# Weights of a two-layer decoder trunk in one tensor in loading order, fetched in pairs of chunks into nine double slots

**Profiler page.** How to read it: one execution, slowest core, us unless ns; L and a number is a source line. 1 busy time by engine, 2 the same in 40 slices (tenths; PEclk the granted TensorE clock), 3 DMA queues, 4 the chain that set the end, 5 groups by cost and what they waited for, 6 DMA issues and landing times.

```text
span 477.5 us, 5928 instructions; the slowest of 8 cores (474.4 to 477.5 us)
## 1 busy us (share of the span) xinstructions
PE 385.5 (81%) x2248; PEld 179.9 (38%) x2248; DVE 62.7 (13%) x199; ACT 68.4 (14%) x187; POOL 14.7 (3%) x25
## 2 busy tenths in 40 slices
PE   2998999999968899999977777776665796675765
PEld 2822236999953523323321222122211532132212
DVE  1300000110388610000000100000001300000001
ACT  2100001200457231111200201010100111010101
POOL 1000000000055000000000000000000000000000
PEclk9999999999998578888888888899999899799899
DMA  7999999999999999999999999999999999999991
GB/s 219 316 339 345 340 340 330 320 336 338 345 345 338 338 336 330 345 340 343 334 342 340 339 345 340 339 336 333 327 343 346 343 346 342 332 338 334 333 332 50
DMA packets 24739, 156.28 MB, mean 327 GB/s; under 512 B 2764, under 2 KB 3788, under 8 KB 9992
## 3 DMA queue, kind: packets, MB, share of 16 engines
q1 hardware_dynamic: 24712, 155.90, 97.0%
HBM read 154.99 MB, written 0.91 MB: 327 GB/s over the span
## 4 chain that ended last, share of the span: by engine, by line
SPq 50%; DMA 21%; PE 20%; issue 4%; DVE 3%; ACT 2%; DVEq 0%; ACTq 0%
SPq L342 49%; PE psum L675 8%; PE psum L703 8%; DMA w_sb<-early_in 7%; DMA w_sb<-late_in 7%; DMA w_sb<-late_out 7%; ACT hidden_room_sb L530 2%; DVE taps_sum_sb L1006 1%; PE psum L623 1%; PE psum L648 1%; DVE taps_sum_sb L1001 0%; PE psum L772 0%; PE psum L767 0%; PE psum L605 0%; DVE norm_room_sb L911 0%
## 5 line engine op out<-in xcount | busy, mean ns | idle before, releaser
L703 PE MATMUL psum<-w_sb,norm_room_sb 128*64 128x512 f32 (+2 forms) x640 | 155.7, 628 | 35.3 <-DMA w_sb<-late_in 28.2
L703 PEld LDWEIGHTS psum<-w_sb,norm_room_sb 128*64 128x64 f32 x640 | 50.2, 151 | 131.9 <-issue 127.1
L703 PE MATMUL psum<-w_sb,hidden_room_sb 128*64 128x512 f32 x260 | 68.3, 651 | 25.3 <-DMA w_sb<-late_out 25.1
L648 PE MATMUL psum<-w_sb,norm_room_sb 128*32 128x512 f32 (+1 forms) x576 | 54.7, 523 | 3.2 <-DMA w_sb<-early_in 3.2
L703 PEld LDWEIGHTS psum<-w_sb,hidden_room_sb 128*64 128x64 f32 x260 | 19.4, 144 | 71.1 <-issue 71.0
L675 PE MATMUL psum<-hidden_room_sb,w_sb 128*128 128x96 f32 x352 | 39.7, 275 | 0.0
L675 PEld LDWEIGHTS psum<-hidden_room_sb,w_sb 128*128 128x128 f32 x352 | 39.5, 192 | 0.4 <-issue 0.4
L648 PEld LDWEIGHTS psum<-w_sb,norm_room_sb 128*32 128x32 f32 x576 | 19.2, 109 | 37.3 <-issue 34.1
L1068 DVE SCALAR_TENSOR_TENSOR w_sb<-psum,r_sb,norm_room_sb 128x512 f32<-128x512 f32 (+1 forms) x9 | 6.4, 706 | 161.0 <-PE psum L703 126.1
L623 PE MATMUL psum<-x_room_sb,w_sb 128*128 128x96 f32 x96 | 13.1, 300 | 9.1 <-DMA w_sb<-early_in 9.1
L563 ACT ACTIVATE norm_room_sb<-psum,r_sb 128x512 f32<-128x512 f32 (+1 forms) x9 | 5.9, 652 | 97.6 <-PE psum L703 97.6
(11 more groups left out here) (94 smaller groups left out, 132.2 us busy)
## 6 DMA issues: line engine op xcount, KB each, us to landing
w_sb<-late_in SPq DMA_DIRECT2D x48, 1024.0 KB, 34.0
w_sb<-late_out SPq DMA_DIRECT2D x31, 1024.0 KB, 31.2
w_sb<-early_in SPq DMA_DIRECT2D x21, 1024.0 KB, 30.4
w_sb<-late_in SPq DMA_DIRECT2D x24, 768.0 KB, 32.0
w_sb<-early_out SPq DMA_DIRECT2D x16, 704.0 KB, 26.6
w_sb<-mix_in SPq DMA_DIRECT2D x10, 1024.0 KB, 29.6
w_sb<-mix_out SPq DMA_DIRECT2D x4, 1024.0 KB, 33.3
w_sb<-late_out SPq DMA_DIRECT2D x3, 512.0 KB, 29.8
```

What stands on the lines that cost most here:

```text
L648: mm = pe.matmul(psum[s * GROUP:(s + 1) * GROUP, EARLY_BANK[t] + g, 0:2 * width], xn[:, k, g * GROUP:(g + 1) * GROUP], w[:, slot(c), at + ...
L703: mm = pe.matmul(psum[half_rows(h), b, 0:rhs[h].shape[-1]], lhs[h], rhs[h], start=start, stop=stop)
```

**Old kernel.**

| what | value |
|---|---|
| time, median of 3 (lowest to highest) | 476.39 us (476.07 to 477.07) |
| span of the profiled execution, slowest core | 477.5 us |
| spans of the 8 cores | 474.4 to 477.5 us |
| PE busy | 385.5 us (81%) |
| DVE, ACT, POOL busy | 62.7, 68.4, 14.7 us |
| queue of the weight loads, share of 16 engines | 97.0% |
| bytes moved, mean rate over the span | 156.28 MB, 327 GB/s |
| packets (under 8 KB) | 24,739 (9,992) |
| median of granted TensorE clock, die 0 and die 1 | 0.911, 0.911 |

**Reference program.**

```python
def rmsnorm(x, g):
    xf = x.astype(jnp.float32)
    y = xf * lax.rsqrt(jnp.mean(xf * xf, axis=-1, keepdims=True) + EPS)
    return (y * g.astype(jnp.float32)).astype(x.dtype)
...
def swiglu(h, w_in, w_out):
    gate, up = jnp.split(h @ w_in, 2, axis=-1)
    return (jax.nn.silu(gate) * up) @ w_out
...
def conv_heads_mixer(h, hist_a, hist_b, w_in, conv_a_w, conv_a_b, ln_a_g, ln_a_b, conv_b_w, w_out):
    z = h @ w_in
...
    out = jnp.concatenate([ya, yb], axis=-1) @ w_out
...
        for l in range(DEPTH):
            x = x + 0.5 * swiglu(rmsnorm(x, norm_g[l, 0]), ffn_w_in[l, 0], ffn_w_out[l, 0])
            h = rmsnorm(x, norm_g[l, 1])
            if l % 2 == 0:
                e = l // 2
                m, ha, hb = conv_heads_mixer(h, hist_a[e], hist_b[e], mix_w_in[e], conv_a_w[e], conv_a_b[e],
                                             ln_a_g[e], ln_a_b[e], conv_b_w[e], mix_w_out[e])
...
            else:
                o = l // 2
                m, hp = pool_mixer(h, hist_pool[o], pos0, pool_w[o], pool_b[o], pool_scale[o])
                new_p.append(hp)
            x = x + m
            x = x + 0.5 * swiglu(rmsnorm(x, norm_g[l, 2]), ffn_w_in[l, 1], ffn_w_out[l, 1])
        y = rmsnorm(x, final_norm_g)
```

**Change tried.** All weights lie in one DRAM tensor `stream`, in the order in which they are loaded. Two neighbouring chunks are fetched by one DMA: each of the 128 partitions gets one contiguous row that holds both chunks' columns (16 KB for two full chunks, 11 or 12 KB or mixed for narrower ones). The first two chunks, the last one of the second SwiGLU block, the chunk before the last, and the last stay single. The ring has nine slots of 16 KB a partition, and the spare room is one such slot. A slot is refilled when both of its chunks have been used, and TensorE waits for a landing only at a slot's first chunk. The matmuls, their order and their operands' contents are the same; `w[:, slot(c), lo:hi]` becomes `weights(c, lo, hi)` wherever weights are read.

```diff
@@ -55,7 +55,7 @@
 
 PAIR = 2 * KD * P
 DOWN = KF * P
-RING, SLOT = 18, PAIR
+RING, SLOT = 9, 2 * PAIR
 SPARE = 2
 EARLY_CHUNKS = KF + 2 * KD
 
...
@@ -133,28 +133,67 @@
 TAPS_UNTIL = (0, 20, 31, 53)
 
 
-def ring_order(c):
-
-    return c if c < SPARE_CHUNK else c - SPARE
-
-
-def ring_chunk(n):
-
-    return n if n < SPARE_CHUNK else n + SPARE
+def chunk_cols(c):
+
+    if KF <= c < A_BASE:
+        return DOWN // 2
+    for base in LATE_FFN_BASE:
+        if base + 2 * KD <= c < base + len(ROUNDS) * KD:
+            return 4 * ROUNDS[2]
+    return PAIR
+
+
+def together(c):
+
+    if c < RAW_FFN:
+        return 1
+    first = next((base for base in reversed(LATE_FFN_BASE) if base <= c), 0)
+    if first == LATE_FFN_BASE[0] and c == C_BASE - LATE_FFN_CHUNKS - 1 or c >= HALVED - 1:
+        return 1
+    return 2
+
+
+LOADS = []
+while sum(n for _, n in LOADS) < CHUNKS:
+    at = sum(n for _, n in LOADS)
+    LOADS.append((at, together(at)))
+LOAD_OF = [i for i, (_, n) in enumerate(LOADS) for _ in range(n)]
+SPARE_LOAD = LOAD_OF[SPARE_CHUNK]
+LOAD_COLS = [sum(chunk_cols(c) for c in range(at, at + n)) for at, n in LOADS]
+STREAM_AT = [P * sum(LOAD_COLS[:i]) for i in range(len(LOADS) + 1)]
+
+
+def ring_order(i):
+
+    return i if i < SPARE_LOAD else i - 1
+
+
+def ring_load(n):
+
+    return n if n < SPARE_LOAD else n + 1
+
+
+def load_slot(i):
+    return RING if i == SPARE_LOAD else ring_order(i) % RING
+
+
+def slot(c):
+    return load_slot(LOAD_OF[c])
+
+
+def first_of_load(c):
+    return c == LOADS[LOAD_OF[c]][0]
+
+
+def offset(c):
+
+    return 0 if first_of_load(c) else chunk_cols(c - 1)
 
 
 def last_part(chunk, part):
 
     n = HALF // LAST_PARTS
     return chunk[:, PAIR // 2:PAIR].rearrange("p (h n) -> p h n", h=2)[:, :, part * n:(part + 1) * n]
-
-
-def is_spare(c):
-    return SPARE_CHUNK <= c < SPARE_CHUNK + SPARE
-
-
-def slot(c):
-    return RING + c - SPARE_CHUNK if is_spare(c) else ring_order(c) % RING
 
 
 def build(nc, a):
...
@@ -166,7 +205,7 @@
         def sem(name):
             return ctx.enter_context(nc.semaphore(name))
 
-        w = sb("w", [P, RING + SPARE, SLOT])
+        w = sb("w", [P, RING + 1, SLOT])
         par = sb("par", [P, PARAMS])
         ones = sb("ones", [P, P])
         eps = sb("eps", [P, 1])
...
@@ -233,6 +272,10 @@
         def bank(b, n):
             return psum[:, b, 0:n]
 
+        def weights(c, lo, hi):
+
+            return w[:, slot(c), offset(c) + lo:offset(c) + hi]
+
         def pcol(c):
             return par[:, c:c + 1]
 
...
@@ -336,10 +379,29 @@
 
         @block.sync
         def _(sp):
-            def load(c, src, n):
-                if not is_spare(c) and ring_order(c) >= RING:
-                    sp.wait_ge(w_used, ring_chunk(ring_order(c) - RING) + 1)
-                sp.dma_start(w[:, slot(c), 0:n], src).then_inc(w_landed[slot(c)], 16)
+            def stream(i):
+
+                return a["stream"][STREAM_AT[i]:STREAM_AT[i + 1]].rearrange("(p n) -> p n", p=P)
+
+            def room(i):
+
+                if i != SPARE_LOAD and ring_order(i) >= RING:
+                    first, count = LOADS[ring_load(ring_order(i) - RING)]
+                    sp.wait_ge(w_used, first + count)
+
+            def load(i):
+                room(i)
+                sp.dma_start(w[:, load_slot(i), 0:LOAD_COLS[i]], stream(i)).then_inc(w_landed[load_slot(i)], 16)
+
+            def load_halved(i):
+                room(i)
+                dst, src = w[:, load_slot(i), 0:PAIR], stream(i)
+                sp.dma_start(dst[:, 0:PAIR // 2], src[:, 0:PAIR // 2]).then_inc(w_landed[load_slot(i)], 16)
+                if i < len(LOADS) - 1:
+                    sp.dma_start(dst[:, PAIR // 2:PAIR], src[:, PAIR // 2:PAIR]).then_inc(half_landed, 16)
+                else:
+                    for part in range(LAST_PARTS):
+                        sp.dma_start(last_part(dst, part), last_part(src, part)).then_inc(last_landed[part], 16)
 
             def parameters():
                 sp.dma_start(par[:, :], a["par"]).then_inc(par_landed, 16)
@@ -349,44 +411,17 @@
                 for h in range(2):
                     sp.dma_start(hist_c[h * ROWS:h * ROWS + HC, :], a["hist_c"][h]).then_inc(hist_c_landed, 16)
 
-            def late_ffn(f):
-                c = LATE_FFN_BASE[f]
-                for t, width in enumerate(ROUNDS):
-                    for k in range(KD):
-                        load(c, a[f"late_in{t}"][f, k], 4 * width)
-                        c += 1
-                for j in range(KF // 2):
-                    if c < HALVED:
-                        load(c, a["late_out"][f, j], PAIR)
-                    else:
-                        load(c, a["late_out"][f, j][:, 0:PAIR // 2], PAIR // 2)
-                    if HALVED <= c < CHUNKS - 1:
-                        sp.dma_start(w[:, slot(c), PAIR // 2:PAIR],
-                                     a["late_out"][f, j][:, PAIR // 2:PAIR]).then_inc(half_landed, 16)
-                    if c == CHUNKS - 1:
-                        for part in range(LAST_PARTS):
-                            src, dst = last_part(a["late_out"][f, j], part), last_part(w[:, slot(c), :], part)
-                            sp.dma_start(dst, src).then_inc(last_landed[part], 16)
-                    c += 1
-
             sp.dma_start(x_gains[:, :], a["x_gains"]).then_inc(x_landed, 16)
 
-            sp.dma_start(w[:, slot(0), 0:PAIR // 2], a["early_in"][0][:, 0:PAIR // 2]).then_inc(first_landed, 16)
-            sp.dma_start(w[:, slot(0), PAIR // 2:PAIR], a["early_in"][0][:, PAIR // 2:PAIR]).then_inc(w_landed[slot(0)], 16)
-            for j in range(1, KF):
-                load(j, a["early_in"][j], PAIR)
-                if j == 3:
+            first_room, first = w[:, load_slot(0), 0:PAIR], stream(0)
+            sp.dma_start(first_room[:, 0:PAIR // 2], first[:, 0:PAIR // 2]).then_inc(first_landed, 16)
+            sp.dma_start(first_room[:, PAIR // 2:PAIR], first[:, PAIR // 2:PAIR]).then_inc(w_landed[load_slot(0)], 16)
+            for i in range(1, LOAD_OF[HALVED]):
+                load(i)
+                if i == 2:
                     parameters()
-            for j in range(2 * KD):
-                load(KF + j, a["early_out"][j], DOWN // 2)
-            for v in range(A_UNITS):
-                load(A_BASE + v, a["mix_in"][v], PAIR)
-            for o in range(KA):
-                load(A_BASE + A_UNITS + o, a["mix_out"][o], PAIR)
-            late_ffn(0)
-            late_ffn(1)
-            load(C_BASE, a["pool_w"], PAIR)
-            late_ffn(2)
+            for i in range(LOAD_OF[HALVED], len(LOADS)):
+                load_halved(i)
             sp.wait_ge(pair_done, A_PAIRS + KA)
             sp.wait_ge(ext_b_ready, 1)
             sp.dma_start(a["new_a"], ext_a[:, :, :]).then_inc(stored, 16)
...
@@ -594,10 +629,13 @@
         @block.tensor
         def _(pe):
             def landed(c):
-                pe.wait_ge(w_landed[slot(c)], 16 if is_spare(c) else 16 * (ring_order(c) // RING + 1))
+
+                i = LOAD_OF[c]
+                if first_of_load(c):
+                    pe.wait_ge(w_landed[load_slot(i)], 16 if i == SPARE_LOAD else 16 * (ring_order(i) // RING + 1))
 
             def tile(c, t):
-                return w[:, slot(c), t * P:(t + 1) * P]
+                return weights(c, t * P, (t + 1) * P)
 
             def norm(n):
                 for m in range(KD):
...
@@ -647,7 +685,7 @@
                             for s in range(QUARTERS):
                                 mm = pe.matmul(psum[s * GROUP:(s + 1) * GROUP, EARLY_BANK[t] + g, 0:2 * width],
                                                xn[:, k, g * GROUP:(g + 1) * GROUP],
-                                               w[:, slot(c), at + 2 * s * width:at + 2 * (s + 1) * width],
+                                               weights(c, at + 2 * s * width, at + 2 * (s + 1) * width),
                                                start=k == 0, stop=k == KD - 1)
                         if (k + 1) % per_chunk == 0:
                             mm.then_inc(w_used, 1)
...
@@ -1116,9 +1154,7 @@
     "x_gains": (P, KD * T + GAINS), "par": (P, PARAMS), "consts": (P, CONSTS),
     "rows": (2 * LATE_ROWS, HALF + LATE_ROWS * P),
     "hist_c": (2, HC, HALF),
-    "early_in": (KF, P, PAIR), "early_out": (2 * KD, P, DOWN // 2),
-    "mix_in": (A_UNITS, P, PAIR), "mix_out": (KA, P, PAIR), "pool_w": (P, PAIR),
-    **{f"late_in{t}": (3, KD, P, 4 * width) for t, width in enumerate(ROUNDS)}, "late_out": (3, KF // 2, P, PAIR),
+    "stream": (STREAM_AT[-1],),
 }
 OUTPUTS = {"y": (P, HALF), "new_a": (P, KA, EA), "new_b": (P, KA, EB), "new_c": (P, HALF), "old_c": (2, HC - STEP, HALF)}
 
...
@@ -1184,22 +1220,27 @@
     mix_out = g["mix_w_out"][0].reshape(KD, P, D)[list(MIX_OUT_TILES)]
     late_in = np.stack([g["ffn_w_in"][0, 1], g["ffn_w_in"][1, 0], g["ffn_w_in"][1, 1]]).reshape(3, KD, P, 4, DFF // 2)
...
```

(54 more changed lines are left out.)

**Predicted.** The prediction took the kernel to be bound by its transfers nearly everywhere; 476.4 us less 10 us for fewer, longer rows, with later slot freeing costing little, gave 466 us, range 454 to 479.

**Outcome.** The kernel needs nearly the same time, 0.45% less.

| kernel | median (lowest to highest), us | ratio to the kernel before, 95% interval |
|---|---|---|
| before | 476.16 (476.07 to 477.07), 5 runs | 1 |
| changed | 474.75 (473.21 to 475.14), 5 runs | 0.9955 [0.9943, 0.9967] |

The change makes the kernel 0.45% faster, 2.1 us by the ratio (1.4 us by the medians). 466 us was forecast. (By the diff the last three chunks stay single, not only the last two.)

A forecast was written before the change was run, and what follows sets the result against it.

The forecast's parts named there:

- That transfers bound nearly all of the time: Every slice between first and last: DMA engines at 9 tenths or more, so time is bytes over rate, bytes staying 156 MB.
- The price of a row, 38 ns: In all weight loads: each row costs an estimated 38 ns per engine, besides 42 ns for each KB.
- the 26 us that was the bound: Over all loads: rows on each engine halve from 1,370, saving 690 x 38 ns = 26 us at most.
- the 10 us, 40% of it: Over all loads: the part of the 26 us taken as gain, since length is not all that sets the rate.
- 4% of room: Load rate: about 358 GB/s a core when both of a pair stream, best slices 345; whole gain could be 4%.
- The coarser slots: Ring, around 150 to 200 us: a slot comes free one chunk later, some 3 us, shortening the lead and costing little.
- The rival that was feared: Load queue: memory sets 340 GB/s, coarser slots stall two or three times, 3 us each and more: 483 us; slower 0.20.

**Why the prediction was wrong: the price of a row.**

**The main cause.** The changed kernel is 0.45% faster (474.75 against 476.16 us, ratio 0.9955) because of two things of opposite sign. Rows of 16 KB instead of 8 KB raise the rate of the loads from 339 to 342 or 343 GB/s, and the transfers end about 4 us earlier. The landings of 2 MB at the end give 1.2 to 1.5 us of it back (and more on single cores): TensorE gets its last chunks in twos, and on the slowest core it has 11.0 us of matmuls behind its last wait, where it had 4.7 us before. Both were tried by themselves: with the double slots kept and the rows put back to 8 KB the ratio to the kernel before was 1.0037, a loss; with the 16 KB rows and the last seven chunks fetched singly it was 0.9929. With only the tensor changed it was 1.0005. That the rows bring the gain is shown by these runs; the price of the landings at the end is clear in the order of the work in the traces, but its size is small beside the intervals of the ratios ([0.9943, 0.9967] for the change, [0.9904, 0.9953] with the seven single chunks).

**That transfers bound nearly all of the time: right.** The DMA share is 1.00 from 120 to 440 us in both kernels, and where 34.6 MB of weights were copied from SBUF at 420 GB/s instead of being read at 344 GB/s the kernel took 456.2 us beside 477.3 us.

**The price of a row, 38 ns: the step that failed.** The forecast took 329 GB/s in a stretch with 5.5 KB rows and 344 GB/s in one with 8 KB rows, put the whole difference down to the length of the rows, and drew a line through the two. Joined rows show otherwise: two 8 KB rows take 769.8 ns and one 16 KB row 763.3 ns, 7 ns saved, and 4 ns on another chip (774.0 and 769.7 ns). On the 610 or so rows fewer on each engine (10,946 packets fewer, of them some 1,200 small ones, over 16) that is 2.6 to 4 us by these packets and 4 to 5 us by the rates of the stretch, not the 26 us that was the bound and not the 10 us, 40% of it, that the forecast kept by judgement. With rows of 4 KB the kernel took 2.4% longer than with 8 KB, 9 ns for each extra row, so the price is nowhere near 38 ns at this length either. The stretch of 344 GB/s was also a good one among stretches with 8 KB rows, whose packets average 340 GB/s; and 6 KB rows, hardly longer than 5.5 KB, ran at 339 GB/s, so something besides length slows the 5.5 KB stretch. What it is stays open: TensorE was busy in all 24.00 us of that stretch and in 15.88 of the 20.00 us of the other, and whether this matters wasn't tried.

**Why there was so little to gain.** It was considered that the cores' memory might already be near what it gives, but the forecast still gave the rate 2%. The copy from SBUF shows the limit: the same engines and rows run at 420 GB/s when DRAM isn't read. The Trainium skill's DMA: Bandwidth & Descriptors (Where 436 GB/s comes from) says that the memory side binds transfers between HBM and SBUF, at about 358 GB/s a core, and the fabric side, 435 GB/s, binds those within SBUF. The traces agree in kind: 339 to 343 GB/s from DRAM and 420 GB/s within SBUF, 4 to 5% and 3% below the page's figures. The forecast set 358 GB/s beside slices of 345 GB/s (the best are 346) and read 4% of room from it; the longest rows tried ran at 343. That the sharing between the two cores of a pair is what holds DRAM there, and not the way in which the engines read it, wasn't tried: all cores run one program in every run.

**The coarser slots: half right.** The forecast put a slot that comes free one chunk later at little, since some 12 MB are under way. The trace agrees: SyncE waits 253 us for slots that one loop of matmuls frees, and the DMA share stays 1.00 from 120 to 440 us. But the forecast looked at freeing alone. The other side of the slot, the landing that TensorE waits for, has doubled as well, and at the end of the kernel nothing hides it. The last three chunks stay single, but just ahead of them TensorE is handed two whole chunks at once, of which the first could have been worked off before the second landed. The rival that was feared, stalls of the queue and 483 us, did not occur. Rows of 8 KB in double slots took 1.0037 against 1.0005 for the same rows in single slots: 0.3%, 1.5 us, for all that the coarseness costs; the two intervals, [1.0022, 1.0053] and [0.9986, 1.0024], overlap at their edge.

**The sum again, by these runs.** Longer rows: about -4 us (the last weights landed 4.4 us earlier after the change, and on another chip 4.2 us earlier with 16 KB rows and the last seven chunks single than with 8 KB rows). Coarse landings at the end: +1.2 us by the mean of the eight cores in the traces, +1.2 us by the run with the last seven chunks single, +1.5 us by the 8 KB rows in double slots. Together -2.5 to -2.8 us; measured -1.4 by the medians and -2.1 by the ratio, whose interval is -1.6 to -2.7 us. Single executions of the changed kernel lie 1.9 us apart (473.21 to 475.14 us), so a difference of half a microsecond can't be resolved here.

**What to carry to other kernels.**

- Before a rate is put down to the length of the rows, compare rows of one kind that are cut or joined, or look for rows of a length between; a line through two stretches takes in everything else that differs between them. Joining rows of 4 KB saved 9 ns here for each row gone, and joining rows of 8 KB 4 to 7 ns.
- A DMA share of 1.00 doesn't say that the DMA engines bind. Here they were just as busy at 340 and at 420 GB/s.
- When a kernel is bound by its loads, the end is the last landing plus the work behind it. Coarsen the stream where TensorE is ahead anyway, and keep the landings small over more than the last three chunks (seven were tried; 1.2 us less by the ratio, with overlapping intervals).

**What was not expected of the hardware.**

TensorE's clock took part in the tail. On core 1 of the changed kernel it stood idle for 3.34 us, waiting for two chunks, and then ran the stretch from 455 to 461 us at a granted clock of 0.51, near the 1.2 GHz level, before it was at 1.00 again. The slowest core of the changed kernel had 0.63 in that stretch, and core 2, which had 1.00, ended 2.1 us earlier than core 1:

```profile
455.00:461.00 6.00, 5.88 (x26) 1.66 (x22) 0.00 (x0) 0.00 (x0) 0.00 (x0) 1.00 0.92 275
```

It worked off 26 matmuls there and core 1 only 14. The last 36 matmuls of this loop took 7.95 us on core 6, whose clock was 1.00, and 10.99 us on core 5, the slowest, whose clock was 0.63 and then 0.81: 3 us more. Before the change, waits of about 1 us stood ahead of each chunk, and the clock of all eight cores was 1.00 from 455 to 466 us.

That the longer wait brought the clock down is likely but only argued. In this trace the four cores whose wait ahead of the last double landing was 1.87 to 3.34 us (0, 1, 5 and 7) had 0.51 to 0.72 in that stretch, three with 1.29 to 1.67 us had 1.00, and core 4, with 1.48 us, ran at 0.81 there as in the 15 us before. But when the changed kernel was run again, two cores with waits of 2.44 and 2.47 us kept 1.00. So the wait alone doesn't decide it.
